# Latent attention in head pairs: whole key tiles from token 0 and value products on alternating column halves

### What is the reference?

```python
def mla_mixer(h, w_dqkv, q_norm, w_uq, kv_norm, w_ukv, w_o, cos, sin):
    ...
    q = (c_q @ w_uq).reshape(B, L, N_HEADS, QK_HEAD_DIM)
    ...
    kv = (c_kv @ w_ukv).reshape(B, L, N_HEADS, QK_NOPE_DIM + V_HEAD_DIM)
    ...
    for start in range(0, L, Q_BLOCK):
        end = start + Q_BLOCK
        ...
        s = jnp.einsum('bqhd,bkhd->bhqk', qb, kb).astype(jnp.float32) * scale
        mask = jnp.arange(start, end)[:, None] >= jnp.arange(end)[None, :]
        s = jnp.where(mask[None, None], s, -jnp.inf)
        p = jax.nn.softmax(s, axis=-1).astype(vb.dtype)
        outs.append(jnp.einsum('bhqk,bkhd->bqhd', p, vb))
    o = jnp.concatenate(outs, axis=1).reshape(B, L, N_HEADS * V_HEAD_DIM)
    return o @ w_o
```

### What does the change do?

Keys are cut into five tiles of 128 from token 0 on, and what lies behind a block's last key is zero: the arrays are wider and GpSimd fills them with zeros during the projections ahead of the attention. So each transpose and each value product has 128 rows. Two heads go through each item together: their value products alternate, one in PSUM partitions 0 to 63 and the next in 64 to 127, and both heads are evacuated in one instruction. The products of a score group come first and then its masks. The transposes of two heads use different PSUM banks where they fit. The four query jobs of the second head pair move ahead of the scores of head 1. The diff, cut to its core:

```diff
+    r_kv = sb("r_kv", [P, KPAD], scope=mla)
+    ct = sb("ct", [P, S2], scope=mla)
+    mask_r = sb("mask_r", [P, 2, P], F32R, mla)
+    mst = sb("mst", [P, 16, 5, 3], scope=mla)
...
+    ckv_hi = sb("ckv_hi", [P, 2, KPAD], F32R, mla)
+    ckv_lo = sb("ckv_lo", [P, 2, KPAD], F32R, mla)
...
-    pr = sb("pr", [P, 2, 1360], scope=mla)
-    pt = sb("pt", [P, 2, 5, P], scope=mla)
-    mask_r = sb("mask_r", [P, 2, P], F32R, mla)
-    mst = sb("mst", [P, 16, 5, 3], scope=mla)
+    pr = sb("pr", [P, 2, 15 * P], scope=mla)
+    pt = sb("pt", [P, 4, 5, P], scope=mla)
...
-        OFF[j] = sum(KEYS[i] for i in ITEMS[:ITEMS.index(j)])
+        OFF[j] = sum((i + 1) * P for i in ITEMS[:ITEMS.index(j)])
     WIDE = PS[0][:, :, :].rearrange("p b c -> p (b c)")
+    TURN = PS[2][:, :, :].rearrange("p b c -> p (b c)")
     PLACE = {4: WIDE[:, 0:528], 2: WIDE[:, 528:800], 1: WIDE[:, 800:944], 3: PS[1][:, 0, 0:400], 0: PS[1][:, 0, 400:416]}
     GROUPS = ((4, 2, 1), (3, 0))
-    SEQ = [(h, j) for h in range(MH) for j in ITEMS]
     NI = len(ITEMS)
+    PAIRS = MH // 2
+    SEQ = [(2 * p + a, j) for p in range(PAIRS) for j in ITEMS for a in range(2)]
...
-    JOB_AT = {}
+    JOB_SLOTS = (0, 1, 2, 3, 4, 5, 6, 7, 8, 9, 10, 10, 11, 12, 13)
+    PRE_JOBS = q_jobs(1)
+    JOB_AT = {x: [] for x in range(len(SEQ))}
     for t in range(MH // 4):
         beside = q_jobs(2 * t + 1) + (kv_jobs(t + 1) + q_jobs(2 * t + 2) if t + 1 < MH // 4 else [])
-        for i, job in enumerate(beside):
-            JOB_AT[4 * NI * t + i] = job
-    JOBS = FIRST_JOBS + [JOB_AT[x] for x in sorted(JOB_AT)]
+        for i, job in zip(JOB_SLOTS, beside):
+            if t or i >= len(PRE_JOBS):
+                JOB_AT[4 * NI * t + i].append(job)
+    JOBS = FIRST_JOBS + PRE_JOBS + [job for x in range(len(SEQ)) for job in JOB_AT[x]]
...
+    SCORES_AT = {4: (2, 0), 6: (2, 1), 7: (3, 0), 9: (3, 1)}
+    def scores_at(x):
+        if x % (2 * NI) not in SCORES_AT:
+            return None
+        d, g = SCORES_AT[x % (2 * NI)]
+        h = 2 * (x // (2 * NI)) + d
+        return (h, g) if h < MH else None
...
+        pe.wait_ge(mla_zero, 1)
         for j in range(5):
-            ins = nc.tensor.matmul(PS[2][:, 0, j:j + 1], r_kv[:, TOK0[j]:TOK0[j] + P], ones[:, 0:1], start=True, stop=True)
+            ins = nc.tensor.matmul(PS[2][:, 0, j:j + 1], r_kv[:, j * P:(j + 1) * P], ones[:, 0:1], start=True, stop=True)
...
-        for j in ITEMS:
-            pe_score(pe, n, 0, j)
-        for x, (h, j) in enumerate(SEQ):
+        for g in range(2):
+            pe_scores(pe, n, 0, g)
+        for job in PRE_JOBS:
+            pe_job(pe, n, job)
+        for g in range(2):
+            pe_scores(pe, n, 1, g)
+        for x in range(len(SEQ)):
             pe_turn(pe, x)
-            if h + 1 < MH and j == GROUPS[0][-1]:
-                for i in GROUPS[0]:
-                    pe_score(pe, n, h + 1, i)
-            if h + 1 < MH and j == GROUPS[1][-1]:
-                for i in GROUPS[1]:
-                    pe_score(pe, n, h + 1, i)
-            if x:
-                pe_values(pe, x - 1)
-            if x in JOB_AT:
-                pe_job(pe, n, JOB_AT[x])
-        pe_values(pe, len(SEQ) - 1)
+            if scores_at(x):
+                pe_scores(pe, n, *scores_at(x))
+            for job in JOB_AT[x]:
+                pe_job(pe, n, job)
+            if x % 2 == 0 and x:
+                pe_values(pe, x // 2 - 1)
+        pe_values(pe, len(SEQ) // 2 - 1)
...
-                        ins = nc.tensor.matmul(bank[:, i * 256:(i + 1) * 256], x[:, k, TOK0[j]:TOK0[j] + P], w, start=st, stop=sp_)
+                        ins = nc.tensor.matmul(bank[:, i * 256:(i + 1) * 256], x[:, k, j * P:(j + 1) * P], w, start=st, stop=sp_)
...
-    def pe_score(pe, n, h, j):
-        q, k = q4[:, h % 4, QROW[j]:QROW[j] + P], k8[:, h % 8, 0:KEYS[j]]
-        if j == GROUPS[0][0]:
+    def pe_scores(pe, n, h, g):
+        if g == 0:
             pe.wait_ge(unit_read, n + q_jobs(h // 2)[0].unit + 1)
         if h:
-            for i in group_of(j):
-                act_m.wait(pe, ("p", h - 1, i))
-        dst, m0, m1 = PLACE[j], mask_r[:, 0, :], mask_r[:, 1, :]
-        if j == 4:
-            nc.tensor.matmul(dst[:, 0:512], q, k[:, 0:512], start=True, stop=False)
-            nc.tensor.matmul(dst[:, 512:], q, k[:, 512:], start=True, stop=False)
-            edge = 512 - (KEYS[4] - P)
-            nc.tensor.matmul(dst[:, 512 - edge:512], m0, m1[:, 0:edge], start=False, stop=True)
-            ins = nc.tensor.matmul(dst[:, 512:], m0, m1[:, edge:], start=False, stop=True)
+            for j in GROUPS[g]:
+                act_m.wait(pe, ("p", h - 1, j))
+        m0, m1 = mask_r[:, 0, :], mask_r[:, 1, :]
+        def product(j, c0, c1, start):
+            q, k = q4[:, h % 4, QROW[j]:QROW[j] + P], k8[:, h % 8, c0:c1]
+            nc.tensor.matmul(PLACE[j][:, c0:c1], q, k, start=start, stop=False)
+        def masked(j, c0, c1, at, stop):
+            return nc.tensor.matmul(PLACE[j][:, c0:c1], m0, m1[:, at:at + c1 - c0], start=False, stop=stop)
+        if g == 0:
+            product(4, 0, 512, True)
+            product(4, 512, 528, True)
+            product(2, 0, KEYS[2], False)
+            product(1, 0, KEYS[1], False)
+            masked(4, KEYS[4] - P, 512, 0, True)
+            masked(4, 512, KEYS[4], 512 - (KEYS[4] - P), False)
+            masked(2, KEYS[2] - P, KEYS[2], 0, False)
+            ins = masked(1, KEYS[1] - P, KEYS[1], 0, True)
         else:
-            nc.tensor.matmul(dst, q, k, start=True, stop=False)
-            w = min(P, KEYS[j])
-            ins = nc.tensor.matmul(dst[:, KEYS[j] - w:], m0, m1[:, 0:w], start=False, stop=True)
-        pe_m.inc(ins, ("s", h, j))
+            product(3, 0, KEYS[3], True)
+            product(0, 0, KEYS[0], False)
+            masked(3, KEYS[3] - P, KEYS[3], 0, False)
+            ins = masked(0, 0, KEYS[0], 0, True)
+        pe_m.inc(ins, ("s", h, g))
+    def turn_at(x):
+        h, j = SEQ[x]
+        at = 512 * (h % 2) if j < 4 else 0
+        return TURN[:, at:at + (j + 1) * P]
     def pe_turn(pe, x):
         h, j = SEQ[x]
-        dve_m.wait(pe, ("pn", h, j))
-        if x:
-            act_m.wait(pe, ("tc",) + SEQ[x - 1])
-        for i in range(1, j + 1):
-            k0 = OFF[j] + TOK0[i]
-            nc.tensor.transpose(PS[2][:, 0, (i - 1) * P:i * P], pr[:, h % 2, k0:k0 + P], ident)
-        pe_m.inc(nc.tensor.transpose(PS[2][0:META, 1, 0:P], pr[:, h % 2, OFF[j]:OFF[j] + META], ident), ("t", h, j))
-    def pe_values(pe, x):
-        h, j = SEQ[x]
-        if j == ITEMS[0] and h >= 2:
-            dve_m.wait(pe, ("ol", h - 2, 1))
-        act_m.wait(pe, ("tc", h, j))
-        p0 = VD * (h % 2)
+        dve_m.wait(pe, ("pn", x))
+        if x and (j == 4 or (j == 2 and h % 2 == 0)):
+            act_m.wait(pe, ("tc", x - 1))
+        elif x >= 2:
+            act_m.wait(pe, ("tc", x - 2))
+        for i in range(j + 1):
+            k0 = OFF[j] + i * P
+            ins = nc.tensor.transpose(turn_at(x)[:, i * P:(i + 1) * P], pr[:, h % 2, k0:k0 + P], ident)
+        pe_m.inc(ins, ("t", x))
+    def pe_values(pe, y):
+        p, j = y // NI, ITEMS[y % NI]
+        if p and j == 4:
+            dve_m.wait(pe, ("ol", p - 1, 1))
+        if p and j == 2:
+            dve_m.wait(pe, ("ol", p - 1, 0))
+        act_m.wait(pe, ("tc", 2 * y + 1))
         nq = META if j == 0 else P
-        dst = PS[3][p0:p0 + VD, 1, 0:P] if j == 4 else PS[3][p0:p0 + VD, 0, TOK0[j]:TOK0[j] + nq]
         for i in range(j + 1):
-            kk = META if i == 0 else P
-            ins = nc.tensor.matmul(dst, v4[0:kk, h // 4 % 2, i, h % 4 * VD:(h % 4 + 1) * VD], pt[0:kk, x % 2, i, 0:nq],
-                                   start=(i == 0), stop=(i == j))
-        pe_m.inc(ins, ("pv", h, j))
+            for a in range(2):
+                h, p0 = 2 * p + a, VD * a
+                dst = PS[3][p0:p0 + VD, 1, 0:P] if j == 4 else PS[3][p0:p0 + VD, 0, QROW[j]:QROW[j] + nq]
+                ins = nc.tensor.matmul(dst, v4[:, h // 4 % 2, i, h % 4 * VD:(h % 4 + 1) * VD], pt[:, (2 * y + a) % 4, i, 0:nq],
+                                       start=(i == 0), stop=(i == j))
+        pe_m.inc(ins, ("pv", y))
...
-            ins = nc.scalar.activation(pt[0:META, x % 2, 0, 0:nq], PS[2][0:META, 1, 0:nq], ACT.Copy)
-            if j:
-                act_m.inc(ins, ("tc0", h, j))
-                ins = nc.scalar.activation(pt[:, x % 2, 1:j + 1, :], PS[2][:, 0, 0:j * P].rearrange("p (i q) -> p i q", q=P),
-                                           ACT.Copy)
-            act_m.inc(ins, ("tc", h, j))
-        def upper(h):
-            p0 = VD * (h % 2)
-            pe_m.wait(act, ("pv", h, ITEMS[-1]))
-            act_m.inc(nc.scalar.activation(XHI[p0:p0 + VD, h // 2, 0:400], PS[3][p0:p0 + VD, 0, 0:400], ACT.Copy), ("oh", h, 0))
-            act_m.inc(nc.scalar.activation(XHI[p0:p0 + VD, h // 2, 400:S2], PS[3][p0:p0 + VD, 1, 0:P], ACT.Copy), ("oh", h, 1))
```

(260 more changed lines are left out.)

### What does the profiler show before the change?

One profiled execution on the slowest core, in us unless ns is written; L12 is line 12 of the kernel. 1 busy time (PEld: TensorE's weight loads), 2 busy tenths in 40 slices (PEclk: granted clock), 3 DMA queues, 4 the chain that ended last, 5 costly groups with the idle time before them and its releaser, 6 DMA issues.

```text
span 2538.5 us, 35141 instructions
## 1 busy us (share of the span) xinstructions
PE 2359.0 (93%) x14099; PEld 2045.0 (81%) x14099; DVE 1180.5 (47%) x1576; ACT 882.6 (35%) x1382; POOL 930.8 (37%) x424
## 2 busy tenths in 40 slices
PE   8999999998898899999899999799999937999998
PEld 6888887777675788888687777699999927999998
DVE  4323146355613542323564554663644575626355
ACT  4223234214433332222354443442333326323233
POOL 2444443421351344444331111433434354344342
PEclk9999999989899999999899999899999969999999
DMA  5333333321341233333210001133233201323321
GB/s 145 91 96 95 92 86 89 83 67 43 90 125 42 67 91 95 96 92 94 79 45 23 22 26 42 43 91 90 85 91 89 70 16 51 91 86 89 92 85 66
DMA packets 355682, 193.58 MB, mean 76 GB/s; under 512 B 7357, under 2 KB 350034, under 8 KB 355554
## 3 DMA queue, kind: packets, MB, share of 16 engines
q1 hardware_dynamic: 355026, 190.61, 25.9%
q10 hardware_dynamic: 528, 1.19, 0.1%
HBM read 189.67 MB, written 2.10 MB: 76 GB/s over the span
## 4 chain that ended last, share of the span: by engine, by line
PE 67%; DVE 18%; ACT 8%; issue 4%; POOL 2%; DVEq 1%; DMA 0%; ACTq 0%; SPq 0%; POOLq 0%
PE PS L527 17%; PE PS L529 17%; PE PS L531 16%; DVE u_conv L891 4%; PE PS L1937 3%; PE PS L1890 2%; DVE g_conv L891 2%; ACT w_hi L480 2%; POOL w_lo L470 1%; DVE u_conv L894 1%; ACT u_conv L844 1%; DVE hid L902 1%; ACT g_conv L832 1%; ACT h_hi L847 1%; DVE g_conv L894 1%
## 5 line engine op out<-in xcount | busy, mean ns | idle before, releaser
L470 POOL TENSOR_TENSOR w_lo<-raw,w_hi 128x1024 fp32r<-128x1024 f32 (+4 forms) x389 | 871.5, 2243 | 1547.0 <-ACT w_hi L480 1547.0
L527 PE MATMUL PS<-XHI,w_hi 128*128 128x512 f32 (+2 forms) x2632 | 739.5, 331 | 46.4 <-DVE XLO L627 39.8
L529 PE MATMUL PS<-XLO,w_hi 128*128 128x512 f32 (+2 forms) x2632 | 729.7, 328 | 0.0
L480 ACT ACTIVATE w_hi<-raw 128x1024 fp32r<-128x1024 f32 (+4 forms) x389 | 379.3, 980 | 1004.7 <-PE PS L531 931.8
L531 PE MATMUL PS<-XHI,w_lo 128*128 128x512 f32 (+2 forms) x2632 | 727.7, 327 | 0.0
L527 PEld LDWEIGHTS PS<-XHI,w_hi 128*128 128x128 f32 x2632 | 444.9, 190 | 108.8 <-issue 47.5
L529 PEld LDWEIGHTS PS<-XLO,w_hi 128*128 128x128 f32 x2632 | 442.9, 189 | 45.9 <-issue 2.9
L531 PEld LDWEIGHTS PS<-XHI,w_lo 128*128 128x128 f32 x2632 | 443.9, 190 | 43.4
L527 PE MATMUL PS<-h_hi,w_hi 128*128 128x512 f32 (+2 forms) x1056 | 283.6, 323 | 11.9 <-DVE h_lo L904 8.4
L529 PE MATMUL PS<-h_lo,w_hi 128*128 128x512 f32 (+2 forms) x1056 | 281.6, 321 | 0.0
L531 PE MATMUL PS<-h_hi,w_lo 128*128 128x512 f32 (+2 forms) x1056 | 281.5, 321 | 0.0
(11 more groups left out here) (302 smaller groups left out, 2533.4 us busy)
## 6 DMA issues: line engine op xcount, KB each, us to landing
raw<-in_ffn_w_up SPq DMA_DIRECT2D x132, 512.0 KB, 3.8
raw<-in_ffn_w_down SPq DMA_DIRECT2D x64, 512.0 KB, 4.0
raw<-in_ffn_w_gate SPq DMA_DIRECT2D x44, 512.0 KB, 3.8
raw<-in_w_in SPq DMA_DIRECT2D x25, 512.0 KB, 3.8
raw<-in_ffn_w_down SPq DMA_DIRECT2D x32, 384.0 KB, 3.4
raw<-in_xattn_w_kv SPq DMA_DIRECT2D x16, 512.0 KB, 3.9
raw<-in_w_out SPq DMA_DIRECT2D x8, 512.0 KB, 3.8
raw<-in_xattn_w_q SPq DMA_DIRECT2D x8, 512.0 KB, 3.8
```

What stands on the lines that cost most here:

```text
L470: ins = nc.gpsimd.tensor_tensor(d, r, h.bitcast(F32), ALU.subtract)
L480: ins = nc.scalar.activation(d, r, ACT.Copy)
L527: nc.tensor.matmul(ps, wh, ahi(k)[:, c:c + w], start=(k == 0), stop=False)
L529: nc.tensor.matmul(ps, wh, alo(k)[:, c:c + w], start=False, stop=False)
```

### How long did it take before?

| | |
|---|---|
| time, median of 3 runs | 2539.12 us (2538.74 to 2540.79) |
| the profiled execution: span | 2538.5 us |
| TensorE matmuls busy (PE) | 2359.0 us (93%) |
| TensorE weight loads busy (PEld) | 2045.0 us (81%) |
| VectorE (DVE) busy | 1180.5 us (47%) |
| ScalarE (ACT) busy | 882.6 us (35%) |
| GpSimd (POOL) busy | 930.8 us (37%) |
| share of the chain that ended last, by engine | PE 67%, DVE 18%, ACT 8%, issue 4% |

### What did the forecast say?

The attention stage was taken to follow the order and pace of TensorE's instructions, busy 211.9 of 219.9 us. Gains of 20 + 15 + 3 less 3 make 35 us, so 2504 us, range 2487 to 2520.

### Faster or slower?

The kernel needs nearly the same time, 0.27% less.

The changed kernel takes 2533.36 us (median of 20 runs, 2525.61 to 2539.84), the kernel before 2539.95 us in 20 runs beside it (2531.63 to 2546.40). The ratio is 0.9973, with a 95% interval of 0.9965 to 0.9982: 0.27% faster, where 2504 us were forecast. The profiled executions differ by 7.7 us (2538.5 and 2530.8 us), but 5.0 of them lie ahead of the attention, where TensorE runs the same work; the profiled executions of this document reach the stage anywhere between 1304.5 and 1311.4 us. So the stage is read by itself, from the first product of the latent norms' sums to the first product behind the attention: 245.6 us before and 241.4 us after.

A forecast was written before the change was run, and what follows sets the result against it.

The forecast's parts named there:

- the halved evacuations are off the path: Attention stage: the halved evacuations and the first-block copies do not lie on the path; no time was put on them.
- The losses: Attention: transposes needing both banks wait for ScalarE's copy, and GpSimd's zero fill can delay a weight split; together 3 us off.
- the sum of 35 us: Attention stage gain: 20 for shapes and entries, 15 for side-by-side streaming, 3 for earlier query jobs, less 3 for waits.
- Its two terms: Value products in attention: less idle time before loads, put at 20 us, and loads streaming side by side, about 15 us.
- Whole tiles and heads in pairs: Value products: 128-row tiles remove 11.0 us of idle time, half the entries and exits about 10 us; put at 20 us.
- Alternation: Value products: neighbours on different column halves may run side by side; full overlap would give 24 us, taken as about 15.
- The jobs brought forward: Ahead of the loop: the second query block's jobs fill part of TensorE's 5.2 us of idle time; 3 us.
- The rival: Value products: each of 240 column-half changes drains the array, 0.17 us each, 41 us; about 2560 us; chance of slower 0.03.

### Why was the prediction wrong?

**The main cause.** The change was forecast at 2504 us (2487 to 2520) and came out at 2533.4 us, 6.6 us faster than before in place of 35. Its new program order has VectorE subtract a finished head pair's output in the same item in which ScalarE copies it. VectorE waits for that copy, and the scaling of the probabilities that TensorE transposes next waits behind it: 18.5 us of TensorE's idle time in 15 places. With VectorE's subtraction one item later, and nothing else changed, the kernel took 2513.4 us: 20.0 us of the missing 29 came back, and TensorE's wait for the scaling fell from 25.5 to 7.0 us. With the two subtractions of the kernel before moved up by one item, to where the changed kernel has them, that kernel took 2584.2 us in place of 2540.3.

**The failed step: "the halved evacuations are off the path".** By duration they are: half as many instructions, on engines busy for less than half of the time. But the program fixes the order on VectorE, and here an instruction that waited held up what stood behind it: VectorE stood idle for 2.19 us ahead of the subtraction, and the scaling came after it. The prediction took the evacuations by their busy time alone and did not read, from the diff, what stands behind them on VectorE. The losses were put at 3 us in all, for waits for ScalarE's copy of the transposes and for the zero fill. Neither shows: TensorE waited for that copy for 1.5 us in 2 places, where it was 2.1 us in 3, and the fill (4 us of GpSimd's time) lies in a stretch in which GpSimd of the kernel before was idle for 26 us.

**TensorE's work: the sum of 35 us was nearly right, but as busy time.** Busy time fell by 33.8 us in the stage, some 1.5 of them by a higher clock ahead of the heads' loop (1.00 in place of 0.86 in its first 12.6 us). In a period of four heads, a quarter of the loop in its middle, it fell from 56.23 to 46.98 us, by 9.3, while the period fell from 57.46 to 54.99 us, by 2.5; idle time rose from 1.2 to 8.0 us. The step from busy time to time is what failed.

**Its two terms were both too large as time.** Whole tiles and heads in pairs were put at 20 us. Without alternation and with the later subtraction, the period of four heads took 53.31 us, 4.15 us below before or 16.6 us over 16 heads, and the kernel took 2525.6 us, 14.7 us less than before. The busy time fell by more, 6.7 us a period or 27 us over 16 heads. The other edits of the change are in this figure, and no run separates them. Alternation was put at 15 us. It was worth 1.9 us of the four-head period in either order of the subtraction, 7.6 us over 16 heads, and 9.0 and 12.2 us by the medians; in busy time 2.8 to 2.9 us a period, some 11 us over 16 heads. So as busy time one term was too small and the other too large, and it was luck that their sum came so near. The overlap itself is full: loads stand 0.049 us apart in place of 0.102. But pairing alone gives part of it, where the second head takes over in the other half.

The Trainium skill says on its page TensorEngine Tiling (Array Packing), under Key Properties, that a change of the tiling mode drains TensorE, while different tiles can work in parallel. The trace agrees: the idle 0.17 us at the step from 16 to 128 rows is gone, it stays where the value products hand over to the 128-column transposes, and no such gap appears where the column half changes.

**The jobs brought forward saved nothing at the start.** 3 us were forecast, from filling TensorE's idle time ahead of the first transposes. That was 25.74 - 20.55 = 5.2 us and is 34.91 - 27.58 = 7.3 us. The four jobs share one bank, and behind each of the first three TensorE waits 0.53 us for VectorE to read it. The wait for the first scaling fell from 1.85 to 0.90 us. Another 1.5 us of idle time is no loss: at the higher clock TensorE reached one wait sooner, which ended 12.59 us behind the stage's start in both kernels.

**The rival fell.** It had every change of column half drain TensorE as a change of rows does, which gave 2560 us; the loads at half the distance exclude it.

**What stays open.** With the later subtraction 9 us are still missing to the forecast. TensorE's idle time in a period of four heads is then 4.7 us, still over the 1.2 of before. Its waits are for VectorE at the shared job bank (1.2 + 0.6 + 0.4 us and smaller ones) and for the scaling behind the maxima of new scores (1.3 us). The difference, 3.5 us a period or 14 us over 16 heads, is more than the 9 us, but neither wait was changed by itself.

### What carries over to other kernels?

Before calling an instruction off the path, list for its engine what stands behind it in program order and which engine waits for that; an evacuation by two engines in turn belongs one step apart in their orders. Value a change to the busiest engine twice: by the busy time it removes, and by the slack its feeders have once it is gone. Products on different column halves overlap even without alternation, where one run ends and the next begins; count only what is left.

### What did the runs show of the hardware?

Float32 products of 128 rows and 64 columns on alternating column halves ran at twice the pace: loads 0.049 us apart, 0.102 us on one half.

Small gaps can cost more than themselves, through the clock. The kernel before kept 0.99 in the loop. With VectorE's two subtractions moved up by one item, TensorE's idle time in the loop grew by 14.1 us, in gaps of at most 1.9 us, the mean granted clock fell to 0.87, and its busy time with the same instructions grew by 28.2 us. The length of a gap does not decide it alone: the changed kernel had six gaps of 1.74 us between 1366 and 1531 us and ran there at 1.00. Its clock was lower ahead of these (0.87 from 1341 to 1366 us), in the last head pair and in the first products behind the loop:

```profile
1531.41:1545.95 14.54, 11.10 (x81) 8.02 (x81) 3.58 (x16) 4.12 (x12) 0.00 (x0) 0.64 0.00 1
```

```profile
1545.95:1560.00 14.05, 14.05 (x103) 14.05 (x104) 3.51 (x3) 2.14 (x3) 2.40 (x1) 0.88 0.12 34
```

Ahead of the first of these TensorE had stood idle for 2.84 us at one transpose. With the later subtraction, the last 19.8 us of the loop ran at 1.00:

```profile
1510.00:1529.83 19.83, 15.02 (x144) 11.01 (x143) 8.96 (x34) 10.21 (x34) 0.00 (x0) 1.00 0.04 12
```

So some of the 20.0 us that this edit gave is clock: 4 x 3.5 = 14 us are waits in the periods of four heads, at 1.00 in both kernels, and the rest comes mostly from the end of the loop, where the stretch from the third item of the last pair on took 10.2 us in place of 14.5.
